# Alternating the score products of the two softmax maps, with both PSUM banks claimed first

## The diff under test

The loop over the two maps moves inside the loop over the pieces of 512 columns. Both claims, and both calls of picks.upto, come ahead of the first product of the unit. The semaphore of each map is raised by that map's last piece. The products themselves and their number are unchanged.

```diff
                 def scores(u):
                     t, h = us[u]
                     cols = (NT * (n - 1) + t + 1) * P
+                    out = []
                     for m in range(2):
                         picks.upto(("S", n, u, m))
-                        ps, full = claim(pe, ("S", n, u, m))
-                        if u == 0 and m == 0:
-                            pe.wait_ge(*evacuated(("QT", n, 1)))
-                            pe.wait_ge(*evacuated(("KT", n, 1)))
-                        rows = slice(DA_D * m, DA_D * (m + 1))
-                        for c in range(0, cols, HALF):
-                            w = min(HALF, cols - c)
+                        out.append(claim(pe, ("S", n, u, m)))
+                    if u == 0:
+                        pe.wait_ge(*evacuated(("QT", n, 1)))
+                        pe.wait_ge(*evacuated(("KT", n, 1)))
+                    for c in range(0, cols, HALF):
+                        w = min(HALF, cols - c)
+                        for m in range(2):
+                            ps, full = out[m]
+                            rows = slice(DA_D * m, DA_D * (m + 1))
                             mm = pe.matmul(ps[:, c:c + w], qT[rows, h, t * P:(t + 1) * P], kv[rows, c // P:(c + w) // P, 0, h * P:(h + 1) * P], start=True, stop=True)
-                        mm.then_inc(full, 1)
+                            if c + w == cols:
+                                mm.then_inc(full, 1)
```

## The program it belongs to

```python
def _diff_attention(q, k, v, lam, slopes):
    ...
        s = jnp.einsum('bhmqd,bhmkd->bhmqk', q_blk, k).astype(jnp.float32) * scale + bias[None, :, None]
        s = jnp.where(dist[None, None, None] >= 0, s, -jnp.inf)
        p = jax.nn.softmax(s, axis=-1)
        w = p[:, :, 0] - lam * p[:, :, 1]
        return jnp.einsum('bhqk,bhkv->bhqv', w.astype(v.dtype), v)
...
def _peer(xn, w_q, sub_keys, expert_u, expert_v):
    ...
        u = expert_u[idx]
        v = expert_v[idx]
        act = jax.nn.gelu(jnp.einsum('thkd,td->thk', u, xb).astype(jnp.float32), approximate=False)
        return jnp.einsum('thk,thkd->td', (g * act).astype(xb.dtype), v)
```

## Where the time went without the edit

| | |
|---|---|
| median of 3 runs | 3611.71 us |
| profiled execution, its span | 3609.94 us, 3608.1 us |
| TensorE matmul busy | 2820.5 us (78%) |
| VectorE busy | 2215.4 us (61%) |
| ScalarE busy | 689.1 us (19%) |
| moved by DMA | 1304.05 MB, mean 361 GB/s |
| share of the 16 DMA engines, gather queue | 72.8% |
| adds of expert rows on TensorE, L946 from rowbuf and kv | 1057.3 and 197.6 us |

### Profiler output for the unedited kernel

One profiled execution on the slowest core, in us unless ns is written; L12 is line 12 of the kernel. 1 busy time (PEld: TensorE's weight loads), 2 busy tenths in 40 slices (PEclk: granted clock), 3 DMA queues, 4 the chain that ended last, 5 costly groups with the idle time before them and its releaser, 6 DMA issues. The chain is left out here.

```text
span 3608.1 us, 31961 instructions
## 1 busy us (share of the span) xinstructions
PE 2820.5 (78%) x11208; PEld 1441.8 (40%) x11208; DVE 2215.4 (61%) x5620; ACT 689.1 (19%) x1257; POOL 1165.4 (32%) x1036
## 2 busy tenths in 40 slices
PE   8889866799987857799988857889987845555555
PEld 3568632356644313446635313345543511111111
DVE  1231277775445896765546886875554698666665
ACT  2230112532111114521111113531111100000000
POOL 0000012443332343443323333433332344444442
PEclk9999987899998989999999978999998977777877
DMA  5324559899999999999999999999999989999998
GB/s 167 108 94 149 170 191 398 352 410 424 418 424 354 387 378 369 402 413 424 419 425 381 387 366 376 393 397 420 419 425 402 418 334 399 427 427 420 427 427 336
DMA packets 212016, 1304.05 MB, mean 361 GB/s; under 512 B 25216, under 2 KB 25744, under 8 KB 80272
## 3 DMA queue, kind: packets, MB, share of 16 engines
q0 software_dynamic: 148608, 1078.00, 72.8%
q1 hardware_dynamic: 63248, 224.01, 16.9%
HBM read 1288.28 MB, written 13.63 MB: 361 GB/s over the span
## 5 line engine op out<-in xcount | busy, mean ns | idle before, releaser
L648 POOL DMA_INDIRECT rowbuf<-in_peer_uv,idx x884 | 1003.4, 1135 | 2190.4 <-PE acc L946 1523.4
L946 PE MATMUL acc<-rowbuf,diag 128*64 128x512 f32 x3536 | 1057.3, 694 | 415.8 <-DVE diag L1658 405.8
L1648 DVE CUSTOM_DVE_ANT_0 rowbuf<-rowbuf,xr 128x1024 f32<-128x1024 f32 x884 | 1058.4, 1221 | 284.9 <-DMA rowbuf<-in_peer_uv,idx 284.3
L946 PEld LDWEIGHTS acc<-rowbuf,diag 128*64 128x64 f32 x3536 | 258.6, 152 | 1021.4 <-DVE diag L1658 541.3
L1228 ACT ACTIVATE acts<-dots 128x2 f32<-128x2 f32 x512 | 104.1, 203 | 2234.8 <-DVE dots L1648 2182.2
L1658 DVE TENSOR_SCALAR diag<-consts,acts,gw 128x64 f32<-128x64 f32 x1024 | 287.5, 345 | 303.3 <-ACT acts L1228 132.7
L697 PE MATMUL bank<-xnT,W 128*128 128x256 f32 x1600 | 368.2, 386 | 0.0
L697 PEld LDWEIGHTS bank<-xnT,W 128*128 128x128 f32 x1600 | 301.0, 192 | 89.9 <-issue 51.0
L683 PE MATMUL bank<-W,xnT 128*128 128x512 f32 x736 | 335.6, 606 | 0.5 <-ACT kv L1001 0.5
L697 PE MATMUL bank<-arena,W 128*128 128x256 f32 x1024 | 246.7, 400 | 56.6 <-DMA W<-in_w_blocks 55.5
L946 PE MATMUL acc<-kv,diag 128*64 128x512 f32 x440 | 197.6, 767 | 71.5 <-DVE diag L1658 71.5
(11 more groups left out here) (198 smaller groups left out, 2382.0 us busy)
## 6 DMA issues: line engine op xcount, KB each, us to landing
W<-in_w_blocks SPq DMA_DIRECT2D x360, 512.0 KB, 7.8
rowbuf<-in_peer_uv,idx POOLq DMA_INDIRECT x884, 14.3
xs<-in_x SPq DMA_DIRECT2D x16, 512.0 KB, 8.6
xr<-x SPq DMA_DIRECT2D x32, 256.0 KB, 12.1
out_y<-xs SPq DMA_DIRECT2D x8, 512.0 KB, 7.7
x<-arena SPq DMA_DIRECT2D x8, 512.0 KB, 23.8
out_y<-xr POOLq DMA_DIRECT2D x8, 512.0 KB, 19.9
xs<-memory SPq DMA_DIRECT2D x3, 1024.0 KB, 9.1
```

Source lines behind the costliest of these rows:

```text
L648: pool.indirect_dma_start(rows[SLOT[g]], None, a["peer_uv"], bass.IndirectOffsetOnAxis(ap=idx[:, at // NB, at % NB:at % NB + 1], axis=0)). ...
L946: mm = pe.matmul(acc[HP * j:HP * (j + 1), h * HALF:(h + 1) * HALF], diag[:, c % DIAGS, j, :], v[:, D + h * HALF:D + (h + 1) * HALF], start ...
L1648: dve.tensor_tensor_reduce(out=u, in0=u, in1=xr[:, t, j, :], scale=1.0, scalar=0.0, op0=ALU.mult, op1=ALU.add, accum_out=dots[:, c % QS, j ...
```

## Expected

The prediction took transfers as the bound from the first gathers on. Of 31 us of TensorE work saved, little would count: a quarter of a ceiling of about 15 us, 4 us, giving 3608 us, range 3596 to 3619.

## Measured

Run time went up by 1.2%.

The changed kernel takes 3655.22 us (median of 6 runs, 3650.33 to 3662.53), the kernel before beside it 3616.68 us (6 runs). The ratio is 1.0115, with a 95% interval of 1.0103 to 1.0126: slower by about 39 us between the medians. The profiled execution has a span of 3650.3 us, 42.2 us more than before.

A forecast was written before the change was run, and what follows sets the result against it.

The forecast's parts named there:

- The transfers as the bound of the attention's stretches: Attention of steps 2, 3, 4: bound by transfers at DMA shares 0.99, 0.98, 0.96; ceiling about 15 us, 4 us expected.
- Later scores: Rival: map 0's scores wait for the moved add, VectorE and ScalarE start 1.9 us later; 3625 us, chance of slower 0.08.
- About 31 us of TensorE's work saved: Units of steps 4, 3 and 2: both maps overlap once the add moves ahead, saving 13 + 10 + 8 = 31 us.
- The saving mostly lengthens waits: TensorE inside each unit: already idle, 2.29 us in one for ScalarE's copy of transposed weights; its gain mostly lengthens such waits.

## Afterwards

### Why the prediction was wrong

The prediction was 3608 us, within 3596 to 3619, and most likely no change. The kernel went from 3616.68 to 3655.22 us, ratio 1.0115 (1.0103 to 1.0126).

**The main cause.** In the kernel before, TensorE did an add of expert rows (four products of 512 columns, 1.94 us) between the scores of map 0 and map 1 in 16 of the 24 units (a unit is one head of one tile) of steps 2 to 4. The change puts that add ahead of both. Moving only the add, with products and claims as before, gave 3651.42 us, ratio 1.0104 (1.0075 to 1.0133); the full change with the add put behind the scores gave 3620.39 us, ratio 1.0019. It is the add's products that cost, not its wait for VectorE: with the wait ahead of the scores and the products behind them the kernel took 3617.38 us (1.0017), and with four products of the same shape ahead that wait for nothing, which is also 30 us of added work, it took 3649.85 us (1.0116).

In 12 of the 16 units another add stands ahead of map 0 already. In the one looked at, VectorE had 4.65 us of other work before it wanted the scores. One add and map 0 took 3.8 us and were hidden behind it; two adds and two maps take 6.3 us and are not. In the other four units VectorE has less to do: in one of them 1.64 us, against 1.55 us for map 0 before and an add and two maps now, and there it waits 3.15 us. In all it waited 17.0 us for scores before and 52.1 us after, and the adds, the freed buffers and the gathers follow it. The loss sits where the adds moved: from one product with V (the attention weights times the values, the last product of a unit) to the next, the 13 intervals with a moved add grew by 30.1 us together, 2.3 each, and the five without one by 3.9 us, 0.8 each.

**The transfers as the bound of the attention's stretches.** This is one of the two steps that failed. The prediction took the DMA shares of 0.96 to 0.99 there as the bound, and its forecast of 3608 us charged nothing for later scores. The high share gave no cover against a slower loop. Step 3's stretch ran at 417 GB/s before and at 356 after, step 4's at 396 and 346, with the same bytes in all. A gather starts only when an add has freed its buffer (its waits for the adds rose from 1523.4 to 1581.8 us for one group of buffers), so a longer unit lowers the rate at once.

**Later scores: 1.9 us in each of some 20 units, of which a third arrives, 3625 us.** The mechanism was named, as the way in which the time could end on the other side, but with a chance of 0.08, and its size is the other step that failed. The count was near (16 units), but what arrived is as much as the whole: 16 x 1.94 = 31 us, where the three stretches grew by 33.2 us. The third was an assumption. The trace of before prices it better. In the 12 units with another add ahead, two adds and both maps (2 x 1.94 + 1.99 = 5.87 us) pass the 4.65 us of other work by 1.2 us. In the other four, one add and both maps (1.94 + 1.57 us) pass the 1.64 us by 1.9 us. That is an estimate of 22 us from one unit of each kind, still short of the 33.2. A part of the rest is that the moved adds ran longer: the two of the unit in step 4 took 4.62 us together and not 3.88.

**About 31 us of TensorE's work saved.** The direction was right and the size too large. TensorE's busy time on score products in steps 2 to 4 fell from 58.1 to 36.2 us, by 21.9. The estimate counted 22 units, and the order of instructions has an add between the maps in 16. The saving comes from the two maps standing next to each other. With the add behind the scores, the busy time was 37.2 us with alternation and 39.7 us without, and the kernel's time the same (3620.39 against 3621.7 us). Of the whole saving nothing was left in TensorE's total: its busy time rose from 2820.5 to 2831.0 us, as the adds took 23.5 us longer (1254.9 to 1278.4) and the products with V 9.6 us (50.1 to 59.7).

**The saving mostly lengthens waits.** TensorE did wait longer, and the prediction left out that its clock falls behind a long wait. Its waits for ScalarE's copy ahead of the product with V grew from 65.0 to 86.8 us. In step 4 these waits were 1.5 to 4.9 us long before and 3.9 to 4.1 us after. Behind a wait of 1.52 us (before) the 14 passes took 1.80 us at a granted clock of 1.00, the level of 2.4 GHz; behind one of 3.89 us (after) they took 3.33 us at 0.50, the level of 1.2 GHz. Behind 3.99 us in the kernel before they took 2.78 us, at a mean of 0.61. The Trainium skill, "TensorE: Matmul & The Clock Gate", Part 1, says that the array falls back to 1.2 GHz when it has been idle; the trace agrees, with the numbers just given. The mean granted clock of the stretch of step 4 fell from 0.92 to 0.85, and VectorE's waits for the products with V grew from 67.5 to 76.9 us. The clock does not decide between a slow and a fast kernel, though. From first to last score product of steps 2, 3 and 4 it was 0.84, 0.80 and 0.86 in the full change with the add behind the scores, whose stretches took 261.4 us. It was 0.88, 0.85 and 0.89 in the kernel with four extra products ahead, whose stretches took 282.2 us. What share of the 39 us the lower clock has was not measured by itself.

**What stays open.** Of the 42.2 us between the two spans, 33.2 lie in the attention stretches; the other 9 are spread over the stretches between and behind them (2.8, 2.3 and 3.9 us) and were not traced to a cause. The 11 us between the estimate of 22 us and the 33.2 us are explained only in part. Nor was it found why the kernel before with the add behind the scores, and not between the maps, is slower by 0.19% (0.06 to 0.33%).

### What to carry to other kernels

When products are moved together on an engine that works in order, look at what used to stand between them: it now stands ahead of the first consumer or behind the last. Measure the cover of that consumer (how long it is busy with other things after the common start) against the work that now comes first. That cover differs from unit to unit where filler work is spread unevenly. Do not take a DMA share near 1 as cover against a slower loop: with the gathers' buffers in a ring, the rate fell here from 417 to 356 GB/s.

### What the runs showed of the hardware

Score products of the two maps use different halves of the array's rows. Where they follow each other without another instruction between, they overlap in full: four passes of one map take 1.98 us in the trace, eight passes of both maps 1.99 us. The ends of products are modelled in the trace, but the starts say the same: in step 4 of the kernel before, the add behind four passes starts 1.91 us after them (2310.97 to 2312.88) and the add behind eight passes 1.92 us (2325.73 to 2327.65). The Trainium skill, "TensorE: Matmul & The Clock Gate", Part 3: Packing small matmuls, says that small matmuls placed on different tiles of the array run in it at the same time; the trace agrees. The order inside the run of products makes no difference that these runs show: piece 0 and piece 1 of map 0, then both of map 1, also took 1.99 us, and the two kernels with the add behind the scores, with and without alternation, differ by 1.3 us in 3620.
